# Toeplitz tile loads and gated-half stores issued by ScalarE, and another spread of block 0's convolution groups

**Trace summary.** One profiled execution on the slowest core, in us unless ns is written; L12 is line 12 of the kernel. 1 busy time (PEld: TensorE's weight loads), 2 busy tenths in 40 slices (PEclk: granted clock), 3 DMA queues, 4 the chain that ended last, 5 costly groups with the idle time before them and its releaser, 6 DMA issues.

```text
span 1019.2 us, 18050 instructions; the slowest of 8 cores (1012.1 to 1019.2 us)
## 1 busy us (share of the span) xinstructions
PE 974.0 (96%) x5928; PEld 479.5 (47%) x5928; DVE 551.6 (54%) x1050; ACT 417.7 (41%) x719; POOL 120.2 (12%) x204
## 2 busy tenths in 40 slices
PE   0799999999999999989999999999999999999996
PEld 0444444444445555545555554444444444444442
DVE  4653345544347666747676766674454734537233
ACT  2543443444235545344535442255335242442411
POOL 2000110110100101000000101111111202112011
PEclk9899999999999999989999999999999999999999
DMA  8996698678797888887859775472635434553242
GB/s 278 335 314 203 183 253 220 191 209 200 205 219 205 231 243 240 233 274 193 261 165 252 223 175 119 145 233 119 208 130 220 141 149 169 193 216 125 104 164 84
DMA packets 128466, 204.52 MB, mean 201 GB/s; under 512 B 82246, under 2 KB 90438, under 8 KB 121208
## 3 DMA queue, kind: packets, MB, share of 16 engines
q1 hardware_dynamic: 119304, 170.33, 55.0%
q0 software_dynamic: 9072, 33.03, 11.6%
HBM read 160.99 MB, written 50.74 MB: 208 GB/s over the span
## 4 chain that ended last, share of the span: by engine, by line
PE 93%; DMA 3%; SPq 1%; DVE 1%; issue 1%; ACT 1%; POOL 0%; DVEq 0%; POOLq 0%; ACTq 0%
PE ps L779 33%; PE ps L826 22%; PE ps L744 20%; PE ps L876 10%; PE ps L771 2%; DMA sb_ada<-w_mod 2%; PE ps L725 1%; PE ps L806 1%; PE ps L788 1%; PE ps L712 1%; DMA sb_T<-taps_scratch 1%; SPq L440 1%; PE ps L759 1%; DVE sb_accq L1103 0%; SPq L412 0%
## 5 line engine op out<-in xcount | busy, mean ns | idle before, releaser
L779 PE MATMUL ps<-sb_hT,sb_wb 128*128 128x512 bf16 x1024 | 241.9, 382 | 0.4 <-ACT sb_vhat L1051 0.2
L744 PE MATMUL ps<-sb_wa,sb_hT 128*128 128x512 bf16 x960 | 210.0, 379 | 0.9 <-ACT sb_hT L926 0.9
L744 PEld LDWEIGHTS ps<-sb_wa,sb_hT 128*128 128x128 bf16 x960 | 93.2, 98 | 112.2 <-issue 3.0
L779 PEld LDWEIGHTS ps<-sb_hT,sb_wb 128*128 128x128 bf16 x1024 | 94.3, 98 | 97.9 <-issue 3.9
L826 PE MATMUL ps<-sb_wout,sb_ybt 128*128 128x512 bf16 x512 | 121.0, 379 | 0.0
L826 PE MATMUL ps<-sb_wout,sb_sga 128*128 128x512 bf16 x512 | 121.0, 379 | 0.0
L876 PE MATMUL ps<-sb_wb,sb_hT 128*128 128x512 bf16 x512 | 114.7, 379 | 0.8 <-DVE sb_ub L1340 0.8
L779 PE MATMUL ps<-sb_hT,sb_wg 128*128 128x512 bf16 x512 | 111.8, 379 | 0.0
L1178 DVE SCALAR_TENSOR_TENSOR sb_Gt<-sb_th,ps 128x512 bf16<-128x512 bf16 x64 | 43.7, 686 | 111.3 <-PE ps L744 110.2
L1062 ACT ACTIVATE sb_sgb<-ps 128x512 bf16<-128x512 f32 x64 | 38.2, 597 | 139.6 <-PE ps L779 139.5
L990 ACT ACTIVATE sb_junk<-sb_xres 128x1024 bf16<-128x1024 f32 x31 | 32.8, 1057 | 152.0 <-DVE sb_xres L1369 152.0
(11 more groups left out here) (84 smaller groups left out, 909.8 us busy)
## 6 DMA issues: line engine op xcount, KB each, us to landing
sb_T<-taps_scratch SPq DMA_DIRECT2D x32, 1024.0 KB, 9.6
sb_xt<-x SPq DMA_DIRECT2D x32, 512.0 KB, 8.5
sb_hT<-hT_scratch SPq DMA_DIRECT2D x16, 1024.0 KB, 9.9
sb_xres<-x SPq DMA_DIRECT2D x32, 512.0 KB, 4.0
out<-sb_xres POOLq DMA_DIRECT2D x31, 512.0 KB, 3.0
sb_Gw<-glu_scratch SPq DMA_DIRECT2D x8, 1344.0 KB, 14.3
conv_scratch<-sb_Gw SPq DMA_DIRECT2D x8, 1029.0 KB
sb_ada<-w_first SPq DMA_DIRECT2D x16, 512.0 KB, 17.6
```

Of the source, the lines that this page charges most:

```text
L744: mm = pe.matmul(ps[:, b, :], lhsT=hT[:, (t // 4) % 2, j, (t % 4) * 128:(t % 4) * 128 + 128], rhs=wa[:, s, j, 512 * u:512 * u + 512], star ...
L779: mm = pe.matmul(ps[:, b, :], lhsT=w[:, j, c * 128:(c + 1) * 128], rhs=hT[:, n % 2, j, :], start=(j == 0), stop=(j == KD - 1))
```

**Starting point.**

| | before |
|---|---|
| median of 3 runs (lowest to highest) | 1020.65 us (1018.46 to 1020.74) |
| the profiled execution's own time | 1020.8 us |
| its span, slowest core (all cores) | 1019.2 us (1012.1 to 1019.2) |
| TensorE matmul busy | 974.0 us (96%) |
| VectorE busy | 551.6 us (54%) |
| ScalarE busy | 417.7 us (41%) |
| GpSimd busy | 120.2 us (12%) |
| TensorE waits for a Toeplitz tile, slowest core | 3.7 us, once |
| DMA share of the 16 engines, 378 to 430 us | 0.82 |

**Computes.**

```python
def conv_group(a, a_glu, a_gate, conv_w, conv_b, ln_g, ln_b):
    a = a * jax.nn.sigmoid(a_glu)
    a = lax.conv_general_dilated(            # depthwise, centred, 31 taps
        a, conv_w.astype(a.dtype), window_strides=(1,),
        padding=[(CONV_HALF, CONV_HALF)],
        dimension_numbers=("NWC", "WIO", "NWC"),
        feature_group_count=D_CONV) + conv_b
    a = jax.nn.silu(layer_norm(a, ln_g, ln_b))
    return a * jax.nn.silu(a_gate)

def gmlp_group(u, v, b_gate, ln_g, ln_b, w_s, b_s):
    v = layer_norm(v, ln_g, ln_b)            # then per 128-position chunk and head
    v = v.reshape(B, S // CHUNK, CHUNK, GMLP_HEADS, GMLP_HEAD_DIM)
    v = jnp.einsum("hpq,bnqhd->bnphd", w_s.astype(v.dtype), v) \
        + jnp.transpose(b_s)[None, None, :, :, None]
    return u * v.reshape(B, S, D_GMLP) * jax.nn.silu(b_gate)

mod = jnp.einsum("bd,de->be", jax.nn.silu(c), w_ada) + b_ada
shift, scale, gate = jnp.split(mod, 3, axis=-1)
h = rms_norm(x, norm_g) * (1.0 + scale[:, None, :]) + shift[:, None, :]
a, a_glu, a_gate, u, v, b_gate = jnp.split(jnp.einsum("bsd,de->bse", h, w_in), SPLITS, axis=-1)
y = jnp.concatenate([conv_group(a, a_glu, a_gate, ...), gmlp_group(u, v, b_gate, ...)], axis=-1)
x = x + gate[:, None, :] * jnp.einsum("bse,ed->bsd", y, w_out)
return rms_norm(x, final_g)
```

**Patch.** The loads of Toeplitz tiles 3 to 31 are issued by ScalarE within its window copies, just before the copy of group 4m - 3 for tile m, instead of by SyncE after group 4m - 9. The copy of group 4m - 3 has just waited for group 4m - 9. The stores of the two halves of ub are issued by ScalarE instead of GpSimd: the first after pair 6, the second in the next block's first v slot, the last of all in the first block of gates. Block 0 spreads its 16 convolution groups over its eight pairs as 0,2,3,3,2,3,1,2 instead of 0,2,2,2,2,2,3,3.

```diff
     def conv_slots(i):
 
         if i == 0:
-            return [0] * 4, [0] + [2] * 5 + [3] * 2
+            return [0] * 4, [0, 2, 3, 3, 2, 3, 1, 2]
...
             def load_T(m):
-                if m >= NTS:
-                    sp.wait_ge(*filled(("cv", GPU * (m - NTS + 1) - 1)))
                 sp.dma_start(out=T[:, m % NTS, :, :],
...
             def conv_dmas(slot):
                 for k in conv_at[slot]:
                     ch = k // GPC
-                    if k % GPU == GPU - 1 and k // GPU + NTS < NTU:
-                        load_T(k // GPU + NTS)
...
-            def store_yb(i, h):
-                po.wait_ge(s_sp, 8 * i + 4 * (h + 1))
-                po.dma_start(out=yb_ap[i, h], in_=ub[:, 4 * h:4 * h + 4, :]).then_inc(st_yb[h], 16)
...
-                store_yb(i, 0)
-                if i < NB - 1:
-                    store_yb(i, 1)
             for t in range(4):
                 c_rstd(t)
-            store_yb(NB - 1, 1)
...
                     if k >= NGP:
                         ac.wait_ge(*filled(("cv", k - NGP)))
+                    m = (k + NGP // 2) // GPU
+                    if NTS <= m < NTU and k == NGP + GPU * (m - NTS + 1) - 1:
+                        ac.dma_start(out=T[:, m % NTS, :, :],
+                                     in_=bass.AP(R_d, m * TU * 128, [[1, 128], [1, TU * 128]])
+                                     ).then_inc(ld_T[m % NTS], 16)
                     ac.activation(out=Gp[:, k % NGP, :, :],
...
+            def store_yb(i, h):
+                ac.wait_ge(s_sp, 8 * i + 4 * (h + 1))
+                ac.dma_start(out=yb_ap[i, h], in_=ub[:, 4 * h:4 * h + 4, :]).then_inc(st_yb[h], 16)
...
                     windows(slot_after.get(("v", i, q)))
+                    if i and q == 0:
+                        store_yb(i - 1, 1)
...
                                   func=AF.Silu).then_inc(s_sgb, 1)
+                    if c == 6:
+                        store_yb(i, 0)
...
                     gate_silu(i, c)
+                    if i == 0 and c == 3:
+                        store_yb(NB - 1, 1)
```

**Estimate beforehand.** The prediction took TensorE, busy 96% of the span, to bound the kernel. From 1020.65 us it took 3.3 us won and added 5 us of tile waits, giving 1022.4 us; it predicted 1022 us, range 1014.5 to 1029 us.

**Effect.** The edit cost 1.0% of the run time.

| | before | after |
|---|---|---|
| median of 6 runs (lowest to highest) | 1020.13 us (1018.29 to 1020.74) | 1031.66 us (1028.97 to 1106.27) |
| ratio, 95% interval | 1 | 1.0100 (1.0084 to 1.0116) |
| the profiled execution's own time | 1020.8 us | 1031.0 us |
| its span, slowest core (all cores) | 1019.2 us (1012.1 to 1019.2) | 1029.5 us (1018.5 to 1029.5) |

The change costs about 1%, 10 us, and the whole interval lies above 1.

The account below looks back on a forecast made before the run.

Parts of the forecast that it names:

- That TensorE bounds the middle stage and only its waits count: Middle stage: TensorE, busy 96% of the whole span, hardly idles there, so only its waits can be won or added.
- That 3.3 us can be won because the one late tile (16) is no longer behind a held queue: Slowest core, middle stage: without its 3.74 us tile wait the next slowest core sets the end, 3.3 us earlier.
- That the lead shrinks, to about 8 us for three tiles (11, 16, 25): ScalarE's window copies: these tiles are issued only about 8 us before use; SyncE's wait ended about two 4.06 us slots before.
- 1.7 us each, 5 us in all, on every core: Middle stage: at the median landing of 9.7 us, TensorE waits some 1.7 us for each of three tiles, 5 us in all.
- That ScalarE's own queue makes some tiles land faster, to be set against the dip of the clock: Tile loads: ScalarE's queue, not held by Gw transfers, lands some faster; set against possible clock dips after waits, no size given.
- That the ub stores and block 0's spread are free: Stores leave GpSimd and come free early enough; block 0 keeps 16 groups, TensorE's work unchanged; no time added.
- The strongest way to the other side, no waits and 1017 us,: Tiles in their own queue land in under 8 us, no core waits, 1017 us; faster by over 0.3% was given 0.36.

**Why the prediction was wrong.**

The prediction was 1022 us, 1014.5 to 1029; the time was 1031.66 us, 1.0100 of before. The main cause of the loss is the move of the Toeplitz tile loads to ScalarE: with this part alone the kernel took 1.0097 of before. It acts in two ways. The loads are issued too late in ScalarE's order for the time that they then take to land, and the tiles in a second queue slow the small-packet convolution stores and Gw loads of SyncE's queue. With the tiles on ScalarE's queue but issued early, the ratio was 1.0045, so issuing them late costs 0.52% (5.3 us) and having them on the second queue 0.45% (4.6 us).

- **That TensorE bounds the middle stage and only its waits count: right, with the clock behind them.** With no wait for a tile or a window copy the stage between the first v matmul and the first gate took 374.1 us on five of eight cores before; after, it took 380.3 to 391.9 us. On the slowest core 13.2 us of the 17.8 are new waits, and the rest is of the size of the lowered clock.
- **That 3.3 us can be won because the one late tile (16) is no longer behind a held queue: wrong.** Tile 16 was late again, 4.67 us on the same core where it had been 3.74. The hold of 7.6 us in SyncE's queue was gone and the lead on that core was even longer, 11.6 us against 8.5, but the landing took 16.1 us against 12.1. On seven of the eight cores this tile had not been waited for by more than 0.8 us before; after, it was late on all eight, by 1.8 to 5.5 us.
- **That the lead shrinks, to about 8 us for three tiles (11, 16, 25): right that it shrinks, wrong in the size and in which tiles.** With the tile move alone these three had leads of 9.2 to 9.7 us on most cores (11.7, 11.7 and 15.4 us before), as ScalarE issues a tile about 1 us ahead of the copies from which the prediction counted. Tile 25 kept no core waiting in either kernel. In the whole change tiles 10, 15, 20 and 21 did, with leads of 11.5 to 11.9 us (13 to 15 us for tile 21), which the prediction took as safe.
- **The term "1.7 us each, 5 us in all, on every core": this is the step that was mis-sized.** It set the median landing of all tiles, 9.7 us, against the lead. Its own rows showed a landing of 12.1 us for tile 16. The waits for tiles came to 4.0 to 9.5 us a core, since the tiles with the short leads are not median ones: tile 16 took 15.2 us to land at the median of the cores, against 9.8 before, 12.7 with the tile move alone and 10.9 on the same queue issued early. In the whole change a store of ub is issued on the same queue 3.3 us ahead of this tile, and hT and output weights are loaded beside it; which of these makes it slow was not tried apart. Landings of 17 to 20 us were there before as well, on tiles whose lead was 19 us and more. A wait is made by the slow landings, not by the median.
- **That ScalarE's own queue makes some tiles land faster, to be set against the dip of the clock: wrong.** The median went from 9.7 to 10.5 us on the slowest core. Nothing paid for the clock: on that core the stage grew 4.6 us beyond its new waits, where the one wait of before had cost 2.8 us beyond itself.
- **What the separate queue does to the other transfers was not in the sum at all.** With tiles issued early there, a Gw load took up to 26.1 us (18.0 at most before), ScalarE waited 9.2 us for it and TensorE 3.6 us. In the full change a convolution store took 30.8 us (at most 14.2 before, on the same core), so the Gw load behind it was issued 18 us later, and TensorE waited 3.1 to 3.7 us for window copies on four cores. With the tiles' bytes halved, the distance between the two queues fell from 0.45% to 0.14%, so most of it goes with those bytes. The 0.14% that is left is within the intervals and not explained.
- **That the ub stores and block 0's spread are free: right when they stand alone.** Alone they measured 0.9984 (0.9971 to 0.9997), slightly faster, with a wait of 0.8 to 1.0 us gone on every core.
- **The strongest way to the other side, no waits and 1017 us,** had its condition nearly met when the tiles were issued early on that queue (no wait for a tile on seven of eight cores), and even then the time was 1022.66 us against 1017.50, with window copies late on seven cores through Gw.

The numbers 0.52%, 0.45% and the other parts' -0.2% come from separate kernels on one chip; that they add up to the whole change is not shown. In the whole change more cores wait for a window copy than with the tile move alone (four against one), and the Gw load after the slow store is issued at up to 401.6 us against 394.2; what the two small parts do to that was not tried. Issuing the tiles late was also costly on the old queue, 1057.33 us against 1017.50 in the one run with a mean granted clock of 0.978 or more on every core, but there late tiles also stood behind the hT loads, and one of them had a lead of 5 us where the move to ScalarE left it 12.9.

**What to carry to other kernels.**

When a transfer moves to another engine's queue, two leads change: that of the transfer, by where the new engine stands in its own order when it reaches the issue, and that of everything it used to queue behind or ahead of. Hold the lead against the slowest landings of the busy stretch (16 us here), not against the median (9.7 us). Here, with the DMA engines 85% busy, the shared queue had also been a priority: small-packet transfers that were first in it lost that when large packets got a queue beside them.

**What the runs showed of the hardware.**

- A large load on ScalarE's queue (1 MB in 8 KB rows) slowed small-packet transfers on SyncE's queue: a Gw load (1344 KB in 256-byte pieces) went from 18.0 us at most to 26.1, and a convolution store from 14.2 us at most to 30.8 on one core.
- A queue with a small-packet transfer in it holds its issuer: two 512 KB weight loads took 24.03 us to issue behind that Gw load, while tile issues on ScalarE's queue took 0.33 to 0.38 us each on that core. Before, a tile issue behind a Gw load had held SyncE for 10.87 us. The Trainium skill, "DMA: Bandwidth & Descriptors", section "Issuing engines are not separate DMA queues", says that other issuing engines only save the sequencer's time, usually small, since all end on the same 16 DMA engines. The trace agrees on the second half (tiles landed no faster: 10.5 us against 9.7); the time saved on the sequencer was not small here.
- A short wait of TensorE can cost more than itself: before, one wait of 3.74 us, with a granted clock of 0.83 from 440 to 460 us, made the stage 380.6 - 374.1 = 6.5 us longer on its core. With the two small parts alone, a wait of 3.0 us on core 1 had a granted clock of 1.00 behind it, and the stage was 376.4 - 373.4 = 3.0 us longer.
